# A decoder layer in one launch: two output banks exchanged, two weight splits moved on VectorE, and the attention's weighted sums over two heads in one matmul

## The edit

The fills `wo1` and `wo2` exchange their banks. The low split of one half of block `ry` (the ninth) is made after the first of the two key copies, where it was made ahead of the copies of `qT`; that of the second half of block `w0` (the 22nd) after the second of the three taps of the short convolution, where it was made after the third. `weighted` multiplies the values with the probabilities of two heads at a time (256 moving columns), one matmul for each half of the output partitions in turn; the compressed values of two heads stand side by side as 128 weight columns.

```diff
+BK = {n: i % 4 for i, n in enumerate(FILLS)}
+BK["wo1"], BK["wo2"] = BK["wo2"], BK["wo1"]
         def bank(n):
-            return psum[:, FI[n] % 4, :]
+            return psum[:, BK[n], :]
...
-            splits(9)
             for t in range(TT):
                 full(dve, f"qT{t}")
...
             for i, name in enumerate(("kTs", "kTw")):
                 full(dve, name)
                 free(v.tensor_scalar(kT[:, i], bank3(name, GROUPS, S), col("kn", 1 + i), None, ALU.mult), name)
+                if i == 0:
+                    splits(9)
...
                 settle()
-            splits(22)
+                if k == 1:
+                    splits(22)
             for i in range(4):
                 merge(0, i)
...
-                for hh in range(HG):
-                    dst = bank(name)[(hh % 2) * HD:(hh % 2 + 1) * HD, (hh // 2) * P:(hh // 2 + 1) * P]
-                    first = True
-                    for br, vv in ((0, kvs), (1, kvw)):
-                        for sbk in range(tt + 1):
-                            t_.matmul(dst, vv[:, sbk, P + g * HD:P + (g + 1) * HD], pT[:, br, sbk, hh, :],
-                                      start=first, stop=False)
-                            first = False
-                    ins = t_.matmul(dst, vbd[:, g, hh, :], pTc[:], start=False, stop=True)
+                first = True
+                for br, vv in ((0, kvs), (1, kvw)):
+                    for sbk in range(tt + 1):
+                        for a in range(2):
+                            t_.matmul(bank(name)[a * HD:(a + 1) * HD, 0:2 * P].rearrange("p (h q) -> p h q", h=2),
+                                      vv[:, sbk, P + g * HD:P + (g + 1) * HD],
+                                      pT[:, br, sbk].rearrange("p (h a) q -> p a h q", a=2)[:, a],
+                                      start=first, stop=False, skip_group_check=True)
+                        first = False
+                for h2 in range(2):
+                    ins = t_.matmul(bank(name)[:, h2 * P:(h2 + 1) * P],
+                                    vbd[:, g, 2 * h2:2 * h2 + 2, :].rearrange("p h d -> p (h d)"), pTc[:],
+                                    start=False, stop=h2 == 1, skip_group_check=True)
```

More of the change, by code:

```diff
@@ L323, in freed @@
         def freed(ins, name):
-            ins.then_inc(bank_free[FI[name] % 4], 1)
+            ins.then_inc(bank_free[BK[name]], 1)
         def used(eng, name):
@@ L631, in _ @@
             g.memset(cmpT[:], 0.0).then_inc(pads, 1)
-            pool.wait_ge(bank_free[FI["par"] % 4], FI["par"] // 4 + 1)
-            pool.wait_ge(bank_free[FI["rx0"] % 4], FI["rx0"] // 4 + 1)
+            pool.wait_ge(bank_free[BK["par"]], FI["par"] // 4 + 1)
+            pool.wait_ge(bank_free[BK["rx0"]], FI["rx0"] // 4 + 1)
             for k in range(RNN_TAPS):
@@ L659, in _ @@
                 t, hf = i // 2, i % 2
-                pool.wait_ge(bank_free[FI[f"wo{i}"] % 4], FI[f"wo{i}"] // 4 + 1)
+                pool.wait_ge(bank_free[BK[f"wo{i}"]], FI[f"wo{i}"] // 4 + 1)
                 if i == 3:
@@ L767, in _ @@
             a.activation(small[0:NCMP, 70:72], small[0:NCMP, 68:70], ACT.Sqrt).then_inc(kc_root, 1)
-            act.wait_ge(bank_free[FI["r1"] % 4], FI["r1"] // 4 + 1)
+            act.wait_ge(bank_free[BK["r1"]], FI["r1"] // 4 + 1)
             for ct in range(CT):
@@ L808, in gates @@
                     last = f"p{BR[BR.index(b) - 1]}_{2 * half + 1}"
-                    act.wait_ge(bank_free[FI[last] % 4], FI[last] // 4 + 1)
+                    act.wait_ge(bank_free[BK[last]], FI[last] // 4 + 1)
                 for t in range(TT):
@@ L864, in _ @@
             splits(30)
-            y_high(2, (bank_free[FI["o3"] % 4], FI["o3"] // 4 + 1))
+            y_high(2, (bank_free[BK["o3"]], FI["o3"] // 4 + 1))
             splits(32)
@@ L889, in squares @@
                 t, hf = i // 2, i % 2
-                act.wait_ge(bank_free[FI[f"wo{i}"] % 4], FI[f"wo{i}"] // 4 + 1)
+                act.wait_ge(bank_free[BK[f"wo{i}"]], FI[f"wo{i}"] // 4 + 1)
                 at = (0, 1, 2, 1)[i] * CB
@@ L974, in free @@
                 freed(ins, name)
-                last[0] = (bank_free[FI[name] % 4], FI[name] // 4 + 1)
+                last[0] = (bank_free[BK[name]], FI[name] // 4 + 1)
             def settle():
@@ L1019, in wait_freed @@
             def wait_freed(eng, name):
-                eng.wait_ge(bank_free[FI[name] % 4], FI[name] // 4 + 1)
+                eng.wait_ge(bank_free[BK[name]], FI[name] // 4 + 1)
             wait_freed(dve, "q1")
@@ L1480, in open_ @@
                 if n >= 4:
-                    pe.wait_ge(bank_free[n % 4], n // 4)
+                    pe.wait_ge(bank_free[BK[name]], n // 4)
             def close(ins, name):
@@ L1486, in wait_freed @@
             def wait_freed(name):
-                pe.wait_ge(bank_free[FI[name] % 4], FI[name] // 4 + 1)
+                pe.wait_ge(bank_free[BK[name]], FI[name] // 4 + 1)
             def split_block(load, channels=False, turned=None):
```

## What the kernel has to compute

```python
xn = rms_norm(x, mix_norm)                        # x: 256 tokens x 1024, float32
(rnn_x, rnn_y, q, kc, vc, ksl, vsl, kwn, vwn, nsa_g,
 sc_b, sc_c, sc_h, merge_g) = split(xn @ w_in)
...
p_s = softmax(q k_sel + mask); o_s = p_s v_sel    # 8 heads of 64 channels, 4 heads share one k and v
p_w = softmax(q k_win + mask); o_w = p_w v_win
p_c = softmax(q k_cmp + mask); o_c = p_c v_cmp    # 15 compressed positions
y_nsa = gc[..., 0:1] * o_c + gc[..., 1:2] * o_s + gc[..., 2:3] * o_w
...
merged = sum(gates[b] * (y[b] @ w_branch_out[b]) for b in range(3))
x = x + merged @ w_out
x = x + hierarchical_moe(rms_norm(x, ffn_norm))   # 32 experts, every expert's weights are read
```

## Baseline

| what | value |
|---|---|
| time, median of 3 runs | 476.08 us (475.95 to 476.08) |
| the profiled execution: its own time / its span | 476.13 us / 474.4 us |
| busy share of the span: PE, DVE, ACT | 87%, 46%, 36% |
| the chain that ended last, by engine | PE 55%, DMA 29%, DVE 10% |
| DMA rate in slices of 11.86 us, from 261 us on | 383, 289, 428, then 421 to 428 up to 451 us (GB/s) |
| granted TensorE clock in 56 to 298 us | 1.00 |

### Profiler output for the unedited kernel

How to read it: one execution, slowest core, us unless ns; L and a number is a source line. 1 busy time by engine, 2 the same in 40 slices (tenths; PEclk the granted TensorE clock), 3 DMA queues, 4 the chain that set the end, 5 groups by cost and what they waited for, 6 DMA issues and landing times.

```text
span 474.4 us, 6698 instructions
## 1 busy us (share of the span) xinstructions
PE 414.7 (87%) x2749; PEld 296.1 (62%) x2749; DVE 217.5 (46%) x332; ACT 171.1 (36%) x264; POOL 40.1 (8%) x66
## 2 busy tenths in 40 slices
PE   1999999999999999999989999999929569285686
PEld 1789999999887888888878753535412415124222
DVE  3667987487799994464574640211100101001011
ACT  4548529964664464244345330210201002010011
POOL 8320390000000000000002200000000000000000
PEclk9999999999999999999999999999969969798699
DMA  8988792454552477797598979999999999999983
GB/s 297 351 251 264 287 390 61 152 178 178 177 178 89 179 256 276 257 411 262 177 350 318 383 289 428 421 421 423 423 425 421 423 421 428 426 422 421 423 289 149
DMA packets 38904, 146.74 MB, mean 309 GB/s; under 512 B 2555, under 2 KB 3696, under 8 KB 27872
## 3 DMA queue, kind: packets, MB, share of 16 engines
q1 hardware_dynamic: 37280, 143.24, 77.9%
q10 hardware_dynamic: 848, 2.62, 1.6%
q0 software_dynamic: 752, 0.55, 0.6%
HBM read 145.35 MB, written 1.05 MB: 309 GB/s over the span
## 4 chain that ended last, share of the span: by engine, by line
PE 55%; DMA 29%; DVE 10%; issue 2%; ACT 2%; SPq 0%; DVEq 0%
DMA ring<-in_exp_w_down 28%; PE psum L1520 16%; PE psum L1516 10%; PE psum L1940 7%; PE psum L1720 5%; PE psum L1770 5%; DVE wl L993 4%; PE psum L1903 2%; PE psum L1895 1%; PE psum L1880 1%; PE psum L1698 1%; DMA tok<-in_x 1%; DVE a_att L1073 1%; PE psum L1618 1%; PE psum L1832 1%
## 5 line engine op out<-in xcount | busy, mean ns | idle before, releaser
L993 DVE TENSOR_TENSOR wl<-ring,wh 128x2048 fp32r<-128x2048 f32 (+1 forms) x38 | 85.2, 2247 | 37.0 <-ACT wh L686 36.8
L686 ACT CAST wh<-ring 128x2048 fp32r<-128x2048 f32 (+1 forms) x38 | 71.0, 1869 | 58.4 <-PE psum L1520 22.4
L1520 PE MATMUL psum<-wh,x_parts 128*128 128x512 f32 (+1 forms) x288 | 65.9, 381 | 0.2 <-ACT a_att L795 0.2
L1461 DVE COPY mix<-psum 128x512 f32<-128x512 f32 x8 | 5.5, 691 | 125.9 <-PE psum L1940 125.9
L1520 PEld LDWEIGHTS psum<-wh,x_parts 128*128 128x128 f32 x288 | 51.8, 188 | 11.2 <-issue 1.1
L1895 PE MATMUL psum<-odd,mix 128*32 128x512 f32 x256 | 32.7, 669 | 18.0 <-DMA odd<-in_exp_w_up 17.4
L944 ACT COPY mix<-psum 128x512 f32<-128x512 f32 x8 | 4.7, 586 | 115.0 <-PE psum L1940 115.0
L1516 PE MATMUL psum<-x_parts,wh 128*128 128x256 f32 x320 | 40.5, 284 | 0.1
L1895 PE MATMUL psum<-a_att,mix 128*32 128x512 f32 x96 | 24.7, 673 | 17.9 <-DMA a_rnn<-in_exp_w_up 16.9
L1516 PEld LDWEIGHTS psum<-x_parts,wh 128*128 128x128 f32 x320 | 39.1, 192 | 0.2
L1520 PE MATMUL psum<-wl,x_parts 128*128 128x512 f32 (+1 forms) x144 | 34.2, 379 | 0.6 <-DVE wl L993 0.6
(11 more groups left out here) (300 smaller groups left out, 596.0 us busy)
## 6 DMA issues: line engine op xcount, KB each, us to landing
ring<-in_w_in SPq DMA_DIRECT2D x12, 2048.0 KB, 7.8
ring<-in_exp_w_down SPq DMA_DIRECT2D x23, 1024.0 KB, 23.5
odd<-in_exp_w_gate SPq DMA_DIRECT2D x16, 1024.0 KB, 23.8
odd<-in_exp_w_up SPq DMA_DIRECT2D x16, 1024.0 KB, 24.9
a_att<-in_exp_w_gate SPq DMA_DIRECT2D x8, 1024.0 KB, 14.0
a_att<-in_exp_w_up SPq DMA_DIRECT2D x8, 1024.0 KB, 16.1
mix<-in_exp_w_down SPq DMA_DIRECT2D x6, 1024.0 KB, 26.5
a_rnn<-in_exp_w_gate SPq DMA_DIRECT2D x4, 1024.0 KB, 20.8
```

Source lines behind the costliest of these rows:

```text
L686: a.copy(high, src).then_inc(hi_ready, 1)
L993: signal(v.tensor_tensor(low, src, halves(m, wh)[1].bitcast(fp32), ALU.subtract), lo_ready, m + 1)
L1461: v.tensor_copy(o_sb[:, CB:], xo[:, 1, :]).then_inc(o_dve, 1)
L1520: ins = t_.matmul(bank(name)[:, 0:n], xp[hf][:, k, i * P:(i + 1) * P], wv[:, k, :], start=start, stop=stop)
```

## Forecast, written ahead of the run

TensorE was taken to bound the kernel up to about 285 us, then the expert-weight stream; 3.4 + 1.7 + 1.0 + 0.2 = 6.3 us saved, less a little for new VectorE waits, gave 470.2 us, range 468.6 to 472.8.

## Timing with the edit

Faster: a run takes 1.4% less time than it did.

The changed kernel takes 469.52 us (four runs, 469.45 to 469.6) against 476.08: a ratio of 0.986, 95% interval 0.9846 to 0.9873. Its profiled execution took 469.52 us, with a span of 467.8 us.

The account below looks back on a forecast made before the run.

Parts of the forecast that it names:

- time saved on TensorE before the expert stage counts one to one: Up to about 285 us TensorE bounds the kernel; time saved there was counted in full at the end.
- the sums overlap fully: Weighted sums, units 0 to 3: matmuls alternating two output-partition halves overlap, giving 1.28 us (units 0, 1) and 2.14 (2, 3).
- The strongest rival of the forecast: Halves run one after another, sums cost 12.0 us instead of 10.2, waits return: about 477.8 us; chance of slower 0.03.
- the term for the sums: Weighted sums of the four units: 2 x 0.45 + 2 x 1.23 = 3.4 us saved.
- The waits: Three TensorE waits removed by exchanged banks and two moved splits, counted at 1.7, 1.0 and 0.2 us.
- The 1.7 us at the output product: With the banks exchanged, wo2 opens on a bank read out long before, so this 1.7 us wait disappears.
- the 1.0 us for the query copy: The query copy ahead of the ninth split frees its bank sooner, which takes away 1.0 us.
- The third wait: 22nd split before the third tap removes 0.7 us; only 0.2 counted, VectorE being nearly full from 130 to 158 us.
- The deduction of 0.4 us for new waits on VectorE: A little taken off the 6.3 us sum of savings for new waits on VectorE.

## Review

### Why the prediction was right in its mechanism and off in its terms

The main cause: TensorE is the limit up to about 285 us, and its path there became 6.6 us shorter; the attention's weighted sums gave 2.6 us of it and three removed waits on VectorE 3.8. With the old sums put back the kernel took 471.97 us, with the old banks 471.6, with both splits at their old places 471.69, against 469.52.

- That time saved on TensorE before the expert stage counts one to one was right: 6.64 us at the experts' first product are 6.61 at the end.
- That the sums overlap fully when the two halves of the output partitions take turns was right: in units 2 and 3, the longer of the attention's four (two blocks of keys for each branch), pairs of records of 256 columns follow each other at 0.215 us. With the halves one behind the other, these two units took 0.91 us longer each, of the 1.02 and 1.07 that they had gained. Units 0 and 1 (one block) lost nothing by it, so their gain of 0.27 and 0.25 us came without strict alternation: four records of one half still overlap with four of the other. With one head to a matmul and the halves in turn, the time was that of the change, 469.6 us (as many multiplications, though part of the sums is left out of that kernel's output). The compressed values taken head by head only moved 0.2 us from the unit to the product behind it. So neither the two-head matmul nor the compressed values side by side adds to the gain, each undone alone.
- The strongest rival of the forecast, no overlap at all and 12.0 us for the sums in place of 10.2, did not come up: even with the halves one behind the other in the program the four units took 2 x 1.49 + 2 x 3.26 = 9.5 us.
- The size of the term for the sums was wrong: 3.4 us forecast, 2.6 measured. The forecast took 1.28 us for units 0 and 1 and 2.14 for 2 and 3, by columns alone; they took 1.48 and 2.34 from their first record to that of the next product. Each pays about 0.2 us where TensorE goes from 64 to 128 weight columns. The durations before held that price, the sum for after left it out: 4 x 0.2 = 0.8 us.
- The waits were undersized. The 1.7 us at the output product, taken away by the exchanged banks, gave 2.0; the 1.0 us for the query copy, taken away by the later ninth split, gave 1.26. A recorded wait runs from the end of the last matmul's record, 0.38 us or more after its start, while a matmul in an unbroken row starts 0.227 us after the one ahead: some 0.15 us more than the recorded wait is lost each time. The first records behind it come slower too: at the output product 12 took 2.84 us, where 12 x 0.227 = 2.72.
- The third wait, 0.7 us for the 22nd split (now made before the third convolution tap), was counted at only 0.2 us, because the merges that free the banks for the transposes behind it come hardly earlier. That effect exists, the transposes took 2.17 us for 1.75, but the gain was 0.58, and in the changed kernel with both splits put back 0.8 us were lost at this place.
- The deduction of 0.4 us for new waits on VectorE found nothing: no wait of that kind came up. The forecast of 470.2 us is 0.7 too high: 0.4 by this deduction, and 0.2 because the traces also differ by that much outside the change. A sum term 0.8 too large and waits 0.9 too small nearly cancel, so the closeness is partly luck.

### What to carry to other kernels

When a matmul uses only half of the output partitions, let neighbours in the program use different halves: two then run at once, and merging heads into wider matmuls need not come with it. Here it was enough that the other half came within about four records; with eight of one half and then eight of the other, 0.91 us was lost. Count the change between weight-tile widths once for every block of such work, about 0.2 us here, also when the old duration already hides it. When a buffer in a fixed rotation stalls the engine that sets the time, look for a neighbour in the rotation that is read out earlier; and price a removed wait somewhat above its recorded length.

### What the runs showed of the hardware

Matmuls on different output partitions can start ahead of earlier ones in the program. Each head of unit 2 in the kernel before has eight records of line 1698, then two of line 1701; its records in order of time:

```profile
160.44 1.15 PE L1698 MATMUL psum<-a_att 128*64 128x128 f32 x10
161.36 0.27 PE L1701 MATMUL psum<-a_att,a_moe 128*64 128x128 f32 x1
```

Ten of line 1698 start before the first of line 1701, so two belong to the next head, on the other half. This reached about four records ahead: with the halves one behind the other, 4 + 4 records still took 1.02 us, as in turn, but 8 + 8 took 2.79 for 1.88. The Trainium skill, TensorE: Matmul & The Clock Gate, The mechanism, says that matmuls start strictly in program order; these rows differ, and the measurement decides.

In the profiled run with the halves one behind the other the granted clock was 0.50 (1.2 GHz for 2.4) from about 263 to 266.4 us, and the 16 records of the gather there took 3.4 us instead of 1.9. Ahead of it TensorE was busy 1.81 of 2 us with short matmuls and transposes; the changed kernel did the same work with 1.79 of 2 us busy and stayed at 1.00. What decides it was not tried. Whether the longer runs of other kernels have this cause is not shown: none of them was profiled, and one of the kernel before, of 477.75 us, has a mean granted clock of 0.961, as the shorter ones do.
